# A hybrid-attention encoder step on one core: set-up stores the relative-bias rows 128 times over, attention reads skewed tiles from them, and x is loaded tile by tile

### What is the reference?

```python
def rel_bias(q_pos, k_pos, table):            # table: (32 buckets, 6 A heads + 4 B heads)
    b = t5_bucket(k_pos[None, :] - q_pos[:, None])
    return jnp.moveaxis(table[b], -1, 0)      # depends on k_pos - q_pos alone

# A: s = q k^T / 8 + rel_bias; own chunk of 64 and the 2 chunks before it, else -1e30; softmax with a sink
# B: s = q k^T / sqrt(32) + rel_bias; all chunks up to the own one, else -1e30; two softmaxes, subtracted
# C: forgetting attention, causal, no relative bias
for l in range(2):
    x = x + concat([A(h), B(h), C(h)]) @ w_out[l]      # h = rms_norm(x) @ w_in[l], split
    x = x + swiglu(rms_norm(x), w_gate[l], w_up[l], w_down[l])
```

### What was edited?

The row is stored 128 times over, once for each partition, and no tile is built on the chip in set-up. `attend` reads the skewed tiles of the prompt straight from those rows, in two halves of 64 queries, and fills the masked blocks from a constant. The tiles of the samples are still written to device memory in set-up, now by DMAs from memory to memory, and they are waited for at the head of `attend`. x comes in nine loads with a semaphore each.

```diff
+        "c_never": np.full((CHUNK, CHUNK), NEG, np.float32),
...
+        t["bias_rel"] = nc.dram_tensor("scratch_bias_rel", (A_HEADS + B_HEADS, P, REL), F32).ap()
...
-            sp.dma_start(batch[:], t["c_batch"]).then_inc(loaded, 16)
-            sp.dma_start(k["x"][:, 0:TP, :], t["x_prompt"].rearrange("a (t p) d -> p (a t) d", p=P)).then_inc(x_in, 16)
+            for i in range(TP):
+                sp.dma_start(k["x"][:, i, :], t["x_prompt"][0, i * P:(i + 1) * P, :]).then_inc(x_in[i], 16)
...
+            sp.dma_start(k["ident"][:], t["c_ident"]).then_inc(ident_in, 16)
+            for h in range(heads):
+                new = t["bias_sa"][h, :, P:2 * P] if h < A_HEADS else t["bias_sb"][h - A_HEADS, :, PAST:PAST + P]
+                sp.dma_start(new, t["c_batch"]).then_inc(filled, 16)
             sp.wait_ge(copied, 1)
-            sp.dma_start(t["bias_rows"], row[:].unsqueeze(1).broadcast_to([heads, COPIES, REL])).then_inc(rows_out, 16)
-            sp.dma_start(k["ident"][:], t["c_ident"]).then_inc(x_in, 16)
-            sp.wait_ge(rows_out, 16)
-            (16 loads of tile_a and tile_b, 20 loads of samp and near, wait for tiles_done,
-             4 stores of the tiles, wait for them)
+            sp.dma_start(t["bias_rel"], row[:].unsqueeze(1).broadcast_to([heads, P, REL])).then_inc(k["rows_out"], 16)
+            sp.wait_ge(filled, 16 * heads)
+            sp.wait_ge(k["rows_out"], 16)
+                for h in range(heads):
+                    tile, n = (t["bias_sa"][h], P) if h < A_HEADS else (t["bias_sb"][h - A_HEADS], PAST)
+                    at = h * P * REL + REL0
+                    past = rows(t["bias_rel"], at - n, [[0, DEC_BATCH], [REL - 1, DEC_SEQ], [1, n]])
+                    sp.dma_start(tile[:, 0:n].rearrange("(b s) c -> b s c", s=DEC_SEQ), past).then_inc(k["bias_out"], 16)
+                    width = n + P
+                    own = rows(tile, n, [[DEC_SEQ * width + DEC_SEQ, DEC_BATCH], [width, DEC_SEQ], [1, DEC_SEQ]])
+                    near = rows(t["bias_rel"], at, [[0, DEC_BATCH], [REL - 1, DEC_SEQ], [1, DEC_SEQ]])
+                    sp.dma_start(own, near).then_inc(k["bias_out"], 16)
+            sp.wait_ge(ident_in, 16)
...
         def _(act):
-            act.wait_ge(x_in, 48)
             for i in range(T):
+                act.wait_ge(x_in[i], 16)
...
                     if kind == "A":
-                        sp.dma_start(add_p[:, b, h, 0:g.width], t["bias_a"][j + 3 * h]).then_inc(sem, 16)
+                        at = (j + 3 * h) * P * REL + REL0 - P
+                        sp.dma_start(add_p[0:CHUNK, b, h, 0:3 * CHUNK], rows(t["bias_rel"], at, [[REL - 1, CHUNK], [1, 3 * CHUNK]])).then_inc(sem, 16)
+                        sp.dma_start(add_p[0:CHUNK, b, h, 3 * CHUNK:2 * P], t["c_never"]).then_inc(sem, 16)
+                        at += CHUNK * (REL - 1) + CHUNK
+                        sp.dma_start(add_p[CHUNK:P, b, h, CHUNK:2 * P], rows(t["bias_rel"], at, [[REL - 1, CHUNK], [1, 3 * CHUNK]])).then_inc(sem, 16)
+                        sp.dma_start(add_p[CHUNK:P, b, h, 0:CHUNK], t["c_never"]).then_inc(sem, 16)
...
                     elif kind == "B":
-                        sp.dma_start(add_p[:, b, h, :], t["bias_b"][2 * j + h]).then_inc(sem, 16)
+                        (the same in three DMAs: two of skewed rows, one of c_never)
...
+            sp.wait_ge(k["rows_out"], 16)
+            sp.wait_ge(k["bias_out"], 16 * BIAS_OUT)
             load_front(groups[0])
```

More of the change, by code:

```diff
@@ L142, in build @@
              "lam": sb("lam", [P, 1])}
-        setup(nc, t, k)
+        for name in ("rows_out", "bias_out"):
+            k[name] = ctx.enter_context(nc.semaphore(name))
+        t["bias_rel"] = nc.dram_tensor("scratch_bias_rel", (A_HEADS + B_HEADS, P, REL), F32).ap()
+        with nc.sbuf_tensor("bias_row", [A_HEADS + B_HEADS, REL], F32) as bias_row:
+            k["bias_row"] = bias_row
+            setup(nc, t, k)
         with nc.Fori(0, DEPTH) as layer:
@@ L148, in build @@
             feed(nc, t, k, layer)
+BIAS_OUT = 2 * (A_HEADS + B_HEADS)
 def setup(nc, t, k):
@@ L156, in setup @@
     buckets = ph.sb("buckets", [N_BUCKETS, REL])
[L157 to L163, removed]
+    row = k["bias_row"]
     pr = ph.ps("pr", [heads, 3 * 512])
[L165 to L168, removed]
+    loaded, product, copied, filled, ident_in = (ph.sem(n) for n in ("loaded", "product", "copied", "filled", "ident_in"))
+    x_in = [ph.sem(f"x_in{i}") for i in range(T)]
+    squared = ph.sem("squared")
     squares = ph.sb("squares", [P, D_MODEL])
@@ L175, in _ @@
             sp.dma_start(buckets[:], t["c_buckets"]).then_inc(loaded, 16)
-            sp.dma_start(batch[:], t["c_batch"]).then_inc(loaded, 16)
-            sp.dma_start(k["x"][:, 0:TP, :], t["x_prompt"].rearrange("a (t p) d -> p (a t) d", p=P)).then_inc(x_in, 16)
-            sp.dma_start(k["x"][:, TP, :], t["x_sample"].rearrange("b s d -> (b s) d")).then_inc(x_in, 16)
-            sp.wait_ge(copied, 1)
-            sp.dma_start(t["bias_rows"], row[:].unsqueeze(1).broadcast_to([heads, COPIES, REL])).then_inc(rows_out, 16)
@@ new lines, in _ @@
+            sp.dma_start(k["x"][:, TP, :], t["x_sample"].rearrange("b s d -> (b s) d")).then_inc(x_in[TP], 16)
+            sp.dma_start(k["ident"][:], t["c_ident"]).then_inc(ident_in, 16)
+            for h in range(heads):
+                new = t["bias_sa"][h, :, P:2 * P] if h < A_HEADS else t["bias_sb"][h - A_HEADS, :, PAST:PAST + P]
+                sp.dma_start(new, t["c_batch"]).then_inc(filled, 16)
+            sp.wait_ge(copied, 1)
+            sp.dma_start(t["bias_rel"], row[:].unsqueeze(1).broadcast_to([heads, P, REL])).then_inc(k["rows_out"], 16)
@@ new lines, in _ @@
+            sp.wait_ge(filled, 16 * heads)
+            sp.wait_ge(k["rows_out"], 16)
+            with nc.allow_non_contiguous_dma(reason="sixteen positions of a batch"):
+                for h in range(heads):
[7 more added lines that the diff above has]
+                    sp.dma_start(own, near).then_inc(k["bias_out"], 16)
@@ L211, in _ @@
         def _(pe):
-            pe.wait_ge(loaded, 48)
+            pe.wait_ge(loaded, 32)
             for a, b in cuts:
@@ L218, in _ @@
         def _(dve):
-            dve.wait_ge(loaded, 48)
             dve.wait_ge(product, 1)
             dve.tensor_copy(row[:], pr[:, 0:REL]).then_inc(copied, 1)
[L222 to L232, removed]
     ph.close()
@@ L863, in attend @@
     sinks_to = [sum(x[0].kind == "A" for x in units[:u]) for u in range(NU + 1)]
-    n_qk = {"A": 2 + 1 + 4, "B": 4 + 1 + 4, "C": 2 + 1 + 6}
+    n_qk = {"A": 2 + 1 + 10, "B": 4 + 1 + 8, "C": 2 + 1 + 6}
     def fresh(g):
@@ L893, in load_front @@
                     if kind == "A":
-                        sp.dma_start(add_p[:, b, h, 0:g.width], t["bias_a"][j + 3 * h]).then_inc(sem, 16)
+                        at = (j + 3 * h) * P * REL + REL0 - P
[4 more added lines that the diff above has]
+                        sp.dma_start(add_p[CHUNK:P, b, h, 0:CHUNK], t["c_never"]).then_inc(sem, 16)
                         sp.dma_start(add_s[:, b, h, 0:g.n_samp], t["bias_sa"][j + 3 * h]).then_inc(sem, 16)
                     elif kind == "B":
-                        sp.dma_start(add_p[:, b, h, :], t["bias_b"][2 * j + h]).then_inc(sem, 16)
+                        at = (A_HEADS + 2 * j + h) * P * REL + REL0 - SEQ + P
+                        sp.dma_start(add_p[0:CHUNK, b, h, 0:SEQ - CHUNK], rows(t["bias_rel"], at, [[REL - 1, CHUNK], [1, SEQ - CHUNK]])).then_inc(sem, 16)
+                        sp.dma_start(add_p[0:CHUNK, b, h, SEQ - CHUNK:SEQ], t["c_never"]).then_inc(sem, 16)
+                        at += CHUNK * (REL - 1)
+                        sp.dma_start(add_p[CHUNK:P, b, h, :], rows(t["bias_rel"], at, [[REL - 1, CHUNK], [1, SEQ]])).then_inc(sem, 16)
                         sp.dma_start(add_s[:, b, h, :], t["bias_sb"][2 * j + h]).then_inc(sem, 16)
```

### What did one profiled run look like?

One profiled execution on the slowest core, in us unless ns is written; L12 is line 12 of the kernel. 1 busy time (PEld: TensorE's weight loads), 2 busy tenths in 40 slices (PEclk: granted clock), 3 DMA queues, 4 the chain that ended last, 5 costly groups with the idle time before them and its releaser, 6 DMA issues. The chain is left out here.

```text
span 3514.1 us, 50348 instructions
## 1 busy us (share of the span) xinstructions
PE 3223.0 (92%) x18146; PEld 2884.4 (82%) x18146; DVE 1718.7 (49%) x4094; ACT 1076.7 (31%) x2321; POOL 54.3 (2%) x32
## 2 busy tenths in 40 slices
PE   0699899998899999999969997999898999999999
PEld 0589777786789999999958896777777999999998
DVE  0444378643244544545445445785434454454454
ACT  1332276553221111111123225665423111111111
POOL 0000010000000000000000001010000000000000
PEclk9899999998999999999989998999998999999999
DMA  7244544333021111111024445525132111111111
GB/s 170 79 138 133 161 122 106 88 82 116 18 66 36 41 49 36 53 37 36 24 92 124 132 136 138 131 69 137 35 94 59 44 36 54 36 36 54 36 36 60
DMA packets 368396, 274.96 MB, mean 78 GB/s; under 512 B 128546, under 2 KB 336366, under 8 KB 368186
## 3 DMA queue, kind: packets, MB, share of 16 engines
q1 hardware_dynamic: 368218, 272.70, 27.5%
HBM read 195.84 MB, written 78.62 MB: 78 GB/s over the span
## 5 line engine op out<-in xcount | busy, mean ns | idle before, releaser
L1515 DVE TENSOR_TENSOR x<-x,ffn_down 128x512 f32<-128x512 f32 x792 | 509.4, 683 | 0.0
L1537 DVE TENSOR_TENSOR ffn_xn<-ffn_xn,ffn_up 128x384 f32<-128x384 f32 x132 | 73.1, 554 | 758.1 <-ACT ffn_xn L1482 758.1
L418 PE MATMUL ffn_up<-ffn_h_hi,ffn_hi_g 128*128 128x384 f32 x1056 | 360.3, 341 | 15.2 <-DVE ffn_h_lo L243 10.5
L419 PE MATMUL ffn_up<-ffn_h_lo,ffn_hi_g 128*128 128x384 f32 x1056 | 359.7, 341 | 0.0
L420 PE MATMUL ffn_up<-ffn_h_hi,ffn_lo_g 128*128 128x384 f32 x1056 | 359.4, 340 | 0.0
L418 PE MATMUL ffn_up<-ffn_h_hi,ffn_hi_u 128*128 128x384 f32 x1056 | 355.2, 336 | 3.2 <-DVE ffn_lo_u L243 3.2
L420 PE MATMUL ffn_up<-ffn_h_hi,ffn_lo_u 128*128 128x384 f32 x1056 | 354.8, 336 | 0.0
L419 PE MATMUL ffn_up<-ffn_h_lo,ffn_hi_u 128*128 128x384 f32 x1056 | 354.8, 336 | 0.0
L991 PE MATMUL att_S<-att_kT,att_qT 128*128 128x512 f32 (+3 forms) x864 | 322.9, 490 | 33.1 <-DMA att_qT<-scratch_qkT 25.9
L1482 ACT ACTIVATE ffn_xn<-ffn_up 128x384 f32<-128x384 f32 x132 | 64.9, 491 | 861.1 <-PE ffn_up L420 861.1
L418 PE MATMUL prj_acc<-prj_w_hi,prj_h_hi 128*128 128x384 f32 (+2 forms) x864 | 318.8, 369 | 0.0
(11 more groups left out here) (173 smaller groups left out, 5352.5 us busy)
## 6 DMA issues: line engine op xcount, KB each, us to landing
ffn_raw_g<-in_w_gate SPq DMA_DIRECT2D x44, 512.0 KB, 4.0
ffn_raw_u<-in_w_up SPq DMA_DIRECT2D x44, 512.0 KB, 5.1
ffn_raw_d<-in_w_down SPq DMA_DIRECT2D x44, 512.0 KB, 5.1
scratch_qkv<-prj_nat SPq DMA_DIRECT2D x72, 192.0 KB, 1.9
prj_w_raw<-in_w_in SPq DMA_DIRECT2D x64, 192.0 KB, 2.6
scratch_qkv<-prj_nat SPq DMA_DIRECT2D x36, 256.0 KB, 2.1
att_kT<-scratch_qkT SPq DMA_DIRECT2D x16, 576.0 KB
att_vn<-scratch_qkv SPq DMA_DIRECT2D x16, 576.0 KB, 8.4
```

Of the source, the lines that this page charges most:

```text
L418: pe.matmul(out, l_hi, r_hi, start=first, stop=False)
L419: pe.matmul(out, l_hi, r_lo, start=False, stop=False)
L1515: dve.tensor_tensor(x, x, down[:, (q * ND + n) % 4, :], ALU.add).then_inc(added, 1)
L1537: dve.tensor_tensor(a32[:, b, :], sg[:, b, :], up[:, b, 1, 0:384], ALU.mult).then_inc(gated, 1)
```

### How fast was the old version?

| | |
|---|---|
| three runs | 3512.14, 3514.25, 3515.47 us; median 3514.25 us |
| span of the profiled execution | 3514.1 us (no other time of it is recorded; it lies within the three runs) |
| TensorE matmuls busy | 3223.0 us, 92% of the span |
| VectorE, ScalarE busy | 1718.7 us (49%), 1076.7 us (31%) |
| TensorE busy, first three of 40 slices (87.9 us each) | 0, 6, 9 tenths |
| load of the prompt's x, 4096 KB | issued at 2.12 us, landed 13.3 us after its issue |
| load of the samples' x, 512 KB | issued at 2.60 us, landed 13.9 us after its issue |
| store of `bias_b` tiles, 2048 KB in rows of 4 KB | landed 8.7 us after its issue |
| store of the row copies, 800 KB in rows of 5120 B | issued at 10.17 us |

### What was expected?

The prediction took SyncE's DMA chain to bound the kernel up to 80.6 us; about 16 us lost in set-up plus 6 us in attention made 22 us, hence 3536 us, range 3498 to 3556 us.

### Faster or slower?

New time over old: 1.0175, so slower.

The changed kernel takes 3574.87 us (median of 4 runs, 3572.04 to 3578.54) against 3513.78 us before: 61 us slower, ratio 1.0175 with a 95% interval of 1.0160 to 1.0189. The direction was forecast; the 22 us of the forecast are about a third of the measured loss, and the time lies above the forecast's upper bound of 3556 us.

A forecast was written before the change was run, and what follows sets the result against it.

The forecast's parts named there:

- the 22 us of the forecast: Whole kernel: about 16 us lost in set-up and 6 us in attention, together 22 us, giving 3536 us.
- set-up's chain of DMAs moves the end one for one: Set-up, up to 80.6 us: TensorE waits for SyncE's DMAs; any microsecond gained or lost there moves the end equally.
- I take it that this rate is a property of the store and not of its shortness: Set-up's row store: the short store's 0.8 us for one packet of a row also holds for the long store.
- The rival, a start-up matter: Row store: slow packets only at start-up; 240 GB/s or more, at most 27 us, kernel 3499 us; faster-side chance 0.22.
- All 16 engines with 80 packets each then need about 64 us: Set-up's grown row store: 0.8 us per packet on 16 engines, about 64 us, ending at 83 us.
- The rest of set-up: Before the store, x, constant fills and queue until about 19 us; after it, twenty small DMAs until 95 to 97 us.
- Attention: Six more DMAs of about 0.47 us before the first group's queries: 3 us per layer, 6 us; later groups nothing.

### Why was the prediction wrong in size?

The main cause of the measured outcome: the store of the bias rows reads ten rows of 5120 bytes, 128 times each, from ten neighbouring partitions, and up to four neighbours share one read port of some 25 GB/s. 4 x 128 x 5120 bytes through such a port take 105 us; the store held set-up for 106.1 us, and `project` started 55.1 us late. With nothing moved but the rows, to every twelfth partition, the store took 28.6 us and the kernel 3499.16 us instead of 3574.87 us.

- **That set-up's chain of DMAs moves the end one for one: right.** In five variants whose `project` (the stage after set-up) starts anywhere from 57.7 to 253 us, that start and TensorE's wait for the first queries give the measured time to within 5 us, which is less than the 15 us by which seven runs of the kernel before lay apart.
- **"I take it that this rate is a property of the store and not of its shortness": right.** Between 20 and 24 us the kernel before moved its rows at 51 GB/s; the long store's second half, with the same eight rows in it, also ran at 51 GB/s. The rival, a start-up matter that a long store would outgrow to 240 GB/s and more, was wrong for this layout. That its 3499 us is what the kernel takes with the rows spread out is a coincidence of the number: a store at 265 GB/s is as fast as the rival had it, but for another reason.
- **"All 16 engines with 80 packets each then need about 64 us": this step failed.** It took 0.8 us for a packet, read from 8 busy engines, as the engine's own price and carried it over to 16 engines: 64 us for the store, where 106.1 us were measured. The 0.8 us was not the engine's price for a packet but its quarter of a shared port: 5120 bytes at 25 / 4 GB/s. More engines on the same port make each packet dearer: with the store cut into one DMA per head, 16 engines were busy, a packet took 2.9 us, and the stores took 223 us in all. And the engines are not 16 either: only ten worked, each, as it seems, with the 128 packets of one row, 128 x 0.82 us = 105 us for the slowest eight. The trace before held the hint: half of the engines idle in a store that had work left. An idle half suggests that the work isn't evenly dealt, so that the share of an engine in the longer store is 128 packets, not 80; with 128 packets of 0.8 us the forecast for the store would have been 102 us. That would have been near the measured time with the wrong cause, since the long store has four rows behind a port as the short one had. The Trainium skill's page "DMA: Bandwidth & Descriptors", section "Why a DMA increments its semaphore by 16 and not by 1", has the rule for the number of engines: it is the largest up to 16 that divides the slowest dimension of both sides, here ten. The traces agree, with shares of 0.61 to 0.64 of 16 engines while all rows have copies left.
- **The rest of set-up: right to a few us.** The queue was free for the store at 14.8 us where 19 us were assumed, and the twenty small DMAs with the change of stage took 14.8 us where 12 to 14 us were. By the sum, set-up was to lose 16 us and lost 55.1 us; the store alone took 42 us more than forecast.
- **Attention: the size right, partly by luck.** 6 us were forecast for six more DMAs of 0.47 us ahead of the first group's queries in each of two layers, and TensorE's wait there grew by 6.4 us. But each DMA ahead of the queries took the queue about 0.61 us, also the four that stood there before the change, and the queries were issued 4.3 us later in the first layer, not 2.8 us. That the wait grew by only 3.0 us is because the first product followed 5.2 us after their issue and not 6.5 us. Nothing was counted for later groups, and nothing showed.

What the change had to offer was also there: without the tile loads, their fills and the tile stores, and with the row store at 28.6 us, set-up ended 22.9 us earlier than before. The place of the rows on the chip turned that into a loss of 55.1 us.

### What carries over to other kernels?

When a transfer is repeated from a few rows, ask behind how many ports of the on-chip memory those rows lie, and divide the bytes of the fullest port by some 25 GB/s. More DMA engines on the same port did not help here, and taking the rows one after the other to employ all sixteen hurt. Rows that a product leaves in its output can be put in other partitions by spreading the columns of its weights; here that made the store's issue at most 0.4 us later, and saved 76 us where the rows were stored 128 times and 7 us where they were stored 16 times. In a trace, set the rate against the busy engines: ten engines with a port each moved 265 GB/s, 26 GB/s each, while ten on three ports moved 76 GB/s and eight on two ports 51 GB/s. Where the rate is that low for the engines, a packet time belongs to the port and may not be carried over to another count of engines.

### What did the runs show of the hardware that was not expected?

- One read port gave 25 GB/s to two and to four engines (50 GB/s for two ports, 76 GB/s for three), and 27 GB/s to sixteen. A single reader got 26 GB/s, so that one engine nearly fills a port.
- Rows that are far apart can share a port: of ten rows in partitions 0, 4, ... 36, two pairs did, and the store took 54.1 us instead of 28.6 us. That the pairs are partitions 0 and 32, and 4 and 36, is what was expected beforehand, and the trace, which names no partitions, does not contradict it.
- Sixteen engines can show 0.96 of their time busy while they move 28 GB/s. The busy share of the DMA engines is not their rate.
- The queue issued ten constant fills of 64 KB each behind the x loads from 7.04 to 14.8 us, and so the store, whose row had been ready at 10.0 us, went out 4.8 us later than it could have.
